# Both token tiles combined in one pass over eight banks, branch products kept in PSUM, router chain reordered

### Which function is being tuned?

```python
h = rmsnorm(x, norm_mix)
p = split_cols(h @ w_in)                       # 2048 x 11,496 columns
branches = stack([nsa(p), hgrn2(p), gla(p)])   # three mixers, each 256 x 512
proj = einsum('nbtw,nwd->nbtd', branches, w_branch)
merged = sum(sigmoid(merge_gate) * proj, axis=0)
x = x + merged @ w_out
h = rmsnorm(x, norm_ffn)
# router: best of 4 groups, best 2 of its 8 experts, weights from two softmaxes
for e in range(32):
    gate, up = split(h @ w_gate_up[e])         # 2048 -> 512 + 512
    y += (silu(gate) * up * combine[:, e]) @ w_down[e]
x = x + y
```

### What was edited?

- Branch stage: the product with the gate is written back into its PSUM bank, and `merged` is added to from there; `prod` is gone. `gate_used` is counted behind the multiply, `panel_read` behind the add (for n = 1, 2). `m_turn_pe` waits for `panel_read`.
- SP stores the gate panel `mg11` behind the load of `br02` instead of behind that of `br01`.
- `nsa_turn_dve` makes the position parts of `ax` first, then v = 0, counts `cmp_in`, then v = 1, then `vz` and `vcb`, and counts again. `cmp1_pe` waits for the first count at v = 0, for the second at v = 1.
- The last `wo` panel is added to x in two halves of 256 columns, and each half is turned by itself.
- ACT computes one unused square root ahead of the last squares.
- The first item's rows are chosen from `x_sb` itself, read with a step of four elements; its one-hot is multiplied by the norm's factor. `choose_rows` for later items waits for all adds of the item before.
- DVE works out ranks, tiles and items (L1825 to L1836) and the first `xt` before it waits for Exp and works out the routing weights.
- `combine` runs once per item, both tiles, eight matmuls into eight banks in two fours; DVE adds the eight. The next item's gate-up waits for the first add, whose bank it uses. Nothing is combined behind the loop, and DVE's loop starts at item 0.

```diff
@@ -193,8 +193,7 @@
-    prod = at("prod", [P, TT * 512], OV + 28 * K)
-    assert STG >= OV + 32 * K
+    assert STG >= OV + 28 * K
...
@@ -554,17 +553,21 @@
-                p3 = prod[:].rearrange("p (a b) -> p a b", a=TT)
-                dve.tensor_tensor(p3, s3, g3, ALU.mult).then_inc(S("panel_read"), 1)
+                dve.tensor_tensor(s3, s3, g3, ALU.mult).then_inc(S("gate_used"), 1)
+                dve.wait_ge(S("gate_used"), b + 1)
+                dve.tensor_tensor(m, m, s3, ALU.add).then_inc(S("panel_read"), 1)
...
-                dve.tensor_tensor(m, m, p3, ALU.add).then_inc(S("gate_used"), 1)
-                dve.wait_ge(S("gate_used"), b + 1)
...
-            dve.tensor_tensor(xs, src[:].rearrange("p (a b) -> p a b", a=TT), xs, ALU.add).then_inc(S("panel_read"), 1)
+            s3 = src[:].rearrange("p (a b) -> p a b", a=TT)
+            if c < 3:
+                dve.tensor_tensor(xs, s3, xs, ALU.add).then_inc(S("panel_read"), 1)
+            else:
+                dve.tensor_tensor(xs[:, :, 0:256], s3[:, :, 0:256], xs[:, :, 0:256], ALU.add).then_inc(S("last_half"), 1)
+                dve.tensor_tensor(xs[:, :, 256:512], s3[:, :, 256:512], xs[:, :, 256:512], ALU.add).then_inc(S("panel_read"), 1)
...
@@ -640,7 +643,7 @@
-        pe.wait_ge(S("gate_used"), 9 + c)
+        pe.wait_ge(S("panel_read"), FIRST_B + 9 + c)
...
@@ -664,8 +667,14 @@
-        pe.wait_ge(S("panel_read"), FIRST_O + c + 1)
-        turn_pe(pe, x_sb, "r", (2 * c, 2 * c + 1), 2)
+        if c < 3:
+            pe.wait_ge(S("panel_read"), FIRST_O + c + 1)
+            turn_pe(pe, x_sb, "r", (2 * c, 2 * c + 1), 2)
+        else:
+            pe.wait_ge(S("last_half"), 1)
+            turn_pe(pe, x_sb, "r", (6,), 2)
+            pe.wait_ge(S("panel_read"), FIRST_O + 4)
+            turn_pe(pe, x_sb, "r", (7,), 2)
...
@@ -769,16 +778,21 @@
+        for v in range(2):
+            link(dve.tensor_copy(ax[:, v, :, 15], px[0][:, v * 32:(v + 1) * 32]))
+        for v in range(2):
+            kc = pn[:, 4 + v, :].rearrange("p (n l) -> p l n", l=16)
+            link(dve.tensor_copy(ax[:, v, 0:16, 0:15], kc[:, :, 0:15]))
+            ins = dve.tensor_copy(ax[:, v, 16:32, 0:15], kc[:, :, 1:16])
+            if v == 0:
+                ins.then_inc(S("cmp_in"), 1)
+            else:
+                link(ins)
...
-        for v in range(2):
-            kc = pn[:, 4 + v, :].rearrange("p (n l) -> p l n", l=16)
-            link(dve.tensor_copy(ax[:, v, 0:16, 0:15], kc[:, :, 0:15]))
-            link(dve.tensor_copy(ax[:, v, 16:32, 0:15], kc[:, :, 1:16]))
-            link(dve.tensor_copy(ax[:, v, :, 15], px[0][:, v * 32:(v + 1) * 32]))
...
-        dve.wait_ge(S("cmp_in"), V("cmp_in") + 1)
+        dve.wait_ge(S("cmp_in"), V("cmp_in") + 2)
...
@@ -786,8 +800,9 @@
+        if part == 0:
+            pe.wait_ge(S("cmp_in"), V("cmp_in") + v + 1)
...
-            pe.wait_ge(S("cmp_in"), V("cmp_in") + 1)
...
@@ -1438,8 +1453,8 @@
-    sums = [pj[1][:, 0:512], pj[1][:, 512:1024], px[2][:], px[3][:]]
-    last_sums = [pj[0][:, 0:512], pj[0][:, 512:1024], px[0][:], px[1][:]]
+    sums = [[(1, 0, px[1][:]), (0, 1, pj[1][:, 512:1024]), (0, 2, px[2][:]), (0, 3, px[3][:])],
+            [(0, 0, pj[1][:, 0:512]), (1, 1, pj[0][:, 0:512]), (1, 2, pj[0][:, 512:1024]), (1, 3, px[0][:])]]
...
@@ -1509,9 +1524,13 @@
+            if key == "br01":
+                old = ""
+            elif key == "br02":
+                old = "mg11"
...
-                sp.wait_ge(S("panel_read"), pi - 1)
+                sp.wait_ge(S("panel_read"), PI[old] + 1)
...
@@ -1560,10 +1579,11 @@
-        sp.wait_ge(S("summed"), (nov + NE) * 8)
+        sp.wait_ge(S("summed"), (nov + NE) * 8 + 5)
...
-            sp.wait_ge(S("summed"), (nov + NE) * 8 + c + 1)
+            if c:
+                sp.wait_ge(S("summed"), (nov + NE) * 8 + (5 + c))
...
@@ -1592,6 +1612,7 @@
+        act.activation(stat[:, 0:1], stat[:, 8:9], ACT.Sqrt)
...
@@ -1659,15 +1680,24 @@
-            if type(n) is not int or n > 1:
-                pe.wait_ge(S("y_ready"), n - 1)
...
+            pe.wait_ge(S("summed"), n * 8)
...
+        def choose_first_rows():
...
+            pe.wait_ge(S("oh_ready"), 1)
+            for tt in range(TT):
+                for c in range(4):
+                    mm = pe.matmul(pj[0][c * 32:(c + 1) * 32, 0:512], oh[:, tt, :],
+                                   x_sb[:, tt, c * 512:(c + 1) * 512].rearrange("p (q j) -> p j q", j=4),
+                                   start=tt == 0, stop=tt == TT - 1)
+            mm.then_inc(S("x_chosen"), 1)
...
@@ -1675,15 +1705,17 @@
-        def combine(n, tt):
...
-            for c in range(4):
-                pe.wait_ge(S("summed"), n * 8 + (4 * tt + c + 1))
-                mm = pe.matmul(sums[c], ohwt[c * 32:(c + 1) * 32, tt * P:(tt + 1) * P], yt[c * 32:(c + 1) * 32, :], start=True, stop=True)
-            mm.then_inc(S("combined"), 1)
+        def combine():
...
+            for four in sums:
+                for tt, c, bank in four:
+                    mm = pe.matmul(bank, ohwt[c * 32:(c + 1) * 32, tt * P:(tt + 1) * P], yt[c * 32:(c + 1) * 32, :], start=True, stop=True)
+                mm.then_inc(S("combined"), 1)
...
+            if peeled != 0:
+                pe.wait_ge(S("summed"), n * 8 + 1)
...
@@ -1702,9 +1734,6 @@
-                if s_ == 0 and peeled != 0:
-                    combine(n - 1, 1)
...
@@ -1726,16 +1755,13 @@
-            combine(n, 0)
-        choose_rows(0)
+            pe.wait_ge(S("xt_ready"), n + 2)
+            combine()
+        choose_first_rows()
...
-        nov = item_loop(pe, item_pe, 2)
-        pe.wait_ge(S("xt_ready"), nov + (NE + 1))
-        for c in range(4):
-            mm = pe.matmul(last_sums[c], ohwt[c * 32:(c + 1) * 32, P:2 * P], yt[c * 32:(c + 1) * 32, :], start=True, stop=True)
-        mm.then_inc(S("combined"), 1)
+        item_loop(pe, item_pe, 2)
...
@@ -1808,10 +1834,24 @@
-        dve.tensor_tensor(oh[:], over(C("slot4")[:, 0:SLOTS], 1, [P, TT, SLOTS]), first_e[:].to_broadcast([P, TT, SLOTS]),
-                          ALU.is_equal).then_inc(S("oh_ready"), 1)
+        for tt in range(TT):
+            ins = dve.tensor_scalar(oh[:, tt, :], C("slot4")[:, 0:SLOTS], first_e[:, tt, :], stat[:, 8 + tt:9 + tt], ALU.is_equal, ALU.mult)
+        ins.then_inc(S("oh_ready"), 1)
...
+        link(dve.tensor_tensor(above[:], rank[:].unsqueeze(3).to_broadcast([P, 3, NE, T // SLOTS - 1]),
...
+        link(dve.tensor_tensor(item[:], item[:], over(C("iota32"), 1, [P, TT, NE]), ALU.add))
+        turned_rows(0)
...
@@ -1822,19 +1862,6 @@
-        link(dve.tensor_tensor(above[:], rank[:].unsqueeze(3).to_broadcast([P, 3, NE, T // SLOTS - 1]),
...
-        link(dve.tensor_tensor(item[:], item[:], over(C("iota32"), 1, [P, TT, NE]), ALU.add))
-        turned_rows(0)
...
@@ -1856,15 +1883,9 @@
-        dve.memset(up[:], 0.0).then_inc(S("summed"), 4)
...
-        def add_rows(n, tt, sums=sums):
-            dve.wait_ge(S("combined"), n * 2 + (tt + 1))
-            for c in range(4):
-                xs = x_sb[:, tt, c * 512:(c + 1) * 512]
-                dve.tensor_tensor(xs, xs, sums[c], ALU.add).then_inc(S("summed"), 1)
...
-        def item_dve(n, first=False):
+        dve.memset(up[:], 0.0).then_inc(S("summed"), 8)
...
+        def item_dve(n):
...
@@ -1872,8 +1893,6 @@
-            if not first:
-                add_rows(n - 1, 1)
...
@@ -1885,10 +1904,12 @@
-            add_rows(n, 0)
-        item_dve(0, True)
-        nov = item_loop(dve, item_dve, 1)
-        add_rows(nov + (NE - 1), 1, last_sums)
+            for half, four in enumerate(sums):
+                dve.wait_ge(S("combined"), n * 2 + (half + 1))
+                for tt, c, bank in four:
+                    xs = x_sb[:, tt, c * 512:(c + 1) * 512]
+                    dve.tensor_tensor(xs, xs, bank, ALU.add).then_inc(S("summed"), 1)
+        item_loop(dve, item_dve)
...
```

18 lines of the change are left out of this document (9 added, 9 removed).

### What did one profiled run look like?

One profiled execution on the slowest core, in us unless ns is written; L12 is line 12 of the kernel. 1 busy time (PEld: TensorE's weight loads), 2 busy tenths in 40 slices (PEclk: granted clock), 3 DMA queues, 4 the chain that ended last, 5 costly groups with the idle time before them and its releaser, 6 DMA issues.

```text
span 1715.4 us, 26625 instructions
## 1 busy us (share of the span) xinstructions
PE 1378.8 (80%) x10701; PEld 880.8 (51%) x10701; DVE 606.1 (35%) x1088; ACT 508.3 (30%) x831; POOL 607.5 (35%) x468
## 2 busy tenths in 40 slices
PE   7999999999999989996866676667667666666665
PEld 7988887888887768873322222222222222222221
DVE  1561243457647555015322222232323132222322
ACT  5533554543453456434101010111111110101011
POOL 5876977697797888860000000000000000000000
PEclk9999999999999999997989988998988998999998
DMA  9844554444455479856999999999999999999997
GB/s 321 227 148 149 181 188 160 165 164 149 148 188 189 117 241 370 315 189 275 427 429 428 429 429 428 428 428 428 428 428 429 429 428 430 428 428 428 428 428 301
DMA packets 111493, 546.81 MB, mean 319 GB/s; under 512 B 21780, under 2 KB 24392, under 8 KB 86344
## 3 DMA queue, kind: packets, MB, share of 16 engines
q1 hardware_dynamic: 111176, 545.94, 80.2%
q10 hardware_dynamic: 256, 0.03, 0.0%
HBM read 537.53 MB, written 8.39 MB: 318 GB/s over the span
## 4 chain that ended last, share of the span: by engine, by line
DMA 45%; PE 43%; DVE 6%; ACT 2%; issue 2%; POOL 1%; SPq 0%; DVEq 0%; ACTq 0%
DMA ring<-in_w_gate_up 44%; PE pj L491 23%; PE pj L499 7%; PE px L1700 6%; PE px L1200 1%; DVE merged L560 1%; POOL wr L455 1%; PE pj L1724 1%; DVE st L1214 1%; DVE zb L1166 1%; PE px L993 1%; DVE wbuf L1135 1%; PE px L923 1%; PE px L637 1%; DVE rr L741 1%
## 5 line engine op out<-in xcount | busy, mean ns | idle before, releaser
L455 POOL TENSOR_TENSOR wr<-ring,wr 128x512 fp32r<-128x512 f32 (+1 forms) x458 | 603.7, 1343 | 154.6 <-ACT wr L450 149.4
L1700 PE MATMUL px<-ring,xt 128*32 128x256 f32 x4032 | 310.7, 458 | 194.8 <-DMA ring<-in_w_gate_up 192.6
L491 PE MATMUL pj<-wr,hr 128*128 128x512 f32 x1920 | 452.9, 393 | 0.8 <-issue 0.6
L491 PEld LDWEIGHTS pj<-wr,hr 128*128 128x128 f32 x1920 | 355.9, 188 | 78.0 <-issue 3.7
L450 ACT ACTIVATE wr<-ring 128x512 fp32r<-128x512 f32 (+1 forms) x464 | 277.3, 621 | 245.4 <-PE pj L491 169.6
L1700 PEld LDWEIGHTS px<-ring,xt 128*32 128x32 f32 x4032 | 133.6, 123 | 383.9 <-DMA ring<-in_w_gate_up 274.3
L1607 ACT ACTIVATE xg<-pj 128x512 f32<-128x512 f32 x33 | 19.7, 597 | 625.8 <-PE pj L1667 625.8
L1724 PE MATMUL pj<-ring,act_t 128*32 128x512 f32 x1024 | 122.4, 611 | 63.4 <-DVE act_t L1884 50.6
L1865 DVE TENSOR_TENSOR x_sb<-x_sb,pj 128x512 f32<-128x512 f32 x128 | 82.2, 684 | 203.0 <-PE px L1682 199.7
L499 PE MATMUL pj<-hr,wr 128*128 128x256 f32 x1104 | 142.1, 290 | 4.1 <-POOL wr L455 2.7
L499 PEld LDWEIGHTS pj<-hr,wr 128*128 128x128 f32 x1104 | 137.9, 194 | 5.9 <-ACT hr L1578 2.4
(11 more groups left out here) (339 smaller groups left out, 998.2 us busy)
## 6 DMA issues: line engine op xcount, KB each, us to landing
ring<-in_w_gate_up SPq DMA_DIRECT2D x126, 2048.0 KB, 27.1
ring<-in_w_down SPq DMA_DIRECT2D x64, 2048.0 KB, 22.3
ring<-in_w_in SPq DMA_DIRECT2D x41, 2048.0 KB, 7.9
ring<-in_w_out SPq DMA_DIRECT2D x8, 2048.0 KB, 9.6
ring<-in_w_branch SPq DMA_DIRECT2D x8, 1024.0 KB, 7.2
gsb<-gates_d SPq DMA_DIRECT2D x12, 512.0 KB, 6.4
ring<-in_w_branch SPq DMA_DIRECT2D x8, 512.0 KB, 6.8
ahead<-in_w_gate_up SPq DMA_DIRECT2D x2, 2048.0 KB, 7.5
```

Source lines behind the costliest of these rows:

```text
L455: e.tensor_tensor(half(lo), src, half(hi).bitcast(F32), ALU.subtract).then_inc(S(done), 1)
L491: mm = pe.matmul(bank[:, tt * 512:(tt + 1) * 512], a_(ah, tt), wu[wh], start=first and n == 0, stop=last and n == 2)
L1700: mm = pe.matmul(px[1][c * 32:(c + 1) * 32, 0:256], xt[:, j, s_ * 32:(s_ + 1) * 32], cols[:, :, c % 2 * 2:c % 2 * 2 + 2], start=s_ == 0 an ...
```

### How long did it take before?

| | us |
|---|---|
| median of 3 runs | 1717.98 (1717.13 to 1719.78) |
| the profiled execution | 1717.33 |
| its span in the trace | 1715.4 |
| PE busy | 1378.8 (80%) |
| DVE busy | 606.1 (35%) |
| ACT busy | 508.3 (30%) |
| POOL busy | 607.5 (35%) |
| HBM read | 537.53 MB |
| mean granted PE clock | 0.941 |

### Did it help?

The edit saved 1.2% of the run time.

| | before | after |
|---|---|---|
| median of the runs, us | 1718.88 (1717.13 to 1721.26) | 1698.75 (1697.10 to 1701.66) |
| the profiled execution | 1717.33 | 1700.03 |
| its span | 1715.4 | 1698.1 |
| GpSimd busy | 607.5 | 604.4 |
| VectorE busy | 606.1 | 590.0 |

The ratio is 0.9884, with an interval of 0.9864 to 0.9904. The forecast was 1698.8. The parts that make the sum were not all as forecast, so I go through the trace stage by stage and note how far each mark of PE (the start of one group of matmuls that both kernels have) has moved against the kernel before.

The account below looks back on a forecast made before the run. PE bounds time to the first expert matmul, weight bytes at 428 GB/s to about 1698, then a dependency chain. 7.5 + 1.4 + 6.0 + 3.3 + 0 + 1.0 = 19.2 off 1717.33, plus 0.65: 1698.8; range 1692 to 1705.

Parts of the forecast that it names:

- Compression stage: NSA stage ahead of cmp1: reordered VectorE list removes PE's 3.30 us gap and 2.8 us of lower clock; taken as 6.0.
- Branch stage: Product in PSUM removes a 5.87 us PE gap and 1.6 of lower clock, 7.5; moved mg11 store gives 1.4.
- gets no turn: Branch stage: a VectorE instruction with two SBUF inputs is blocked while GpSimd has a next one ready; add took 14.08 us.
- The second half of the claim: Branch stage: a VectorE instruction reading PSUM and one SBUF tile is not blocked; the add would take 1.23 us.
- In-place multiplication in PSUM: Branch stage: multiply bounded by 1.22 and 2.44 us, taken as 1.22; later bank release hidden with 3 us to spare.
- Router: Chain to the first expert: earlier logits, choosing without waiting for h, earlier item numbers; xt ready at 787.95 against 791.26, gain 3.3.
- faster gate-up: First expert's matmuls: up to 1.7 us more if PE's smaller gaps let the clock rise earlier.
- Rival C: Router: the 16-byte step doubles choosing, xt at 791.6 and the router gives nothing; 1702.4 us, chance 0.15.
- Rival B: Branch stage: second SBUF input is not the cause; add stays blocked or PE waits later, 7.5 us lost; 1706.3, chance 0.11.
- Iterations: Expert loop: PE starts the next item about 1.2 us later, covered by the full DMA queue; costed at 0.
- rival D: Expert iterations: sums make an item longer than its 29.4 us of weight loads; 1 us beyond gives 1727, chance 0.03.
- Tail: After the last down matmul: adds end 3.2 us earlier, but queued output stores take part back; ends 0.5 and 3.1, taken 1.0.

Follow-up runs that it names:

- the last series: Later runs in which the unaltered changed kernel was measured again beside the kernel before (1718.67): 1696.08 us, ratio 0.9871.
- the first series: Runs in which the changed kernel was first measured beside the kernel before: 1698.75 us, ratio 0.9884.
- fillers: Changed kernel plus unused TensorE matmuls into a free PSUM bank during the router chain's waits: 1695.62 us, ratio 0.9873.
- the plain order: Kernel with fillers, first rows chosen from x without the 16-byte step, which the four turns take instead: 1696.45 us, ratio 0.9867.

### Why was the prediction right or wrong?

**The sum.** 19.2 us were forecast and 17.3 came in the profiled pair. By the medians it was 20.1 beside the kernel before, and 22.6 in the last series (1718.67 to 1696.08). The range held. That the forecast fell on the median of the first series within 0.1 us is luck: against the sum the profiled execution lost 1.8 in the first norm, 1.6 in the router and 1.0 in the tail, and won 1.6 of clock, 0.4 in the branch stage and 0.3 in the compression.

**Compression stage: forecast 6.0, measured 6.3.** Right with its cause in the trace: the wait and the slow matmuls behind it went together, here and alone. The time of the part alone (3.8 us less, up to no change) neither confirms nor denies the size.

**Branch stage: forecast 8.9 for the two edits, measured 9.3; the reason was wrong in part.** The prediction said that an add with two SBUF inputs gets no turn while GpSimd always has a next instruction ready. One side of it held: with the product in PSUM no add was ever held, in ten profiles (1.22 each), and adds of two SBUF tiles took up to 2.4 us where they were not held. The step that failed is "gets no turn" as the cause of the 14.08 us. The store's move alone removed them, and in the profile of the compression stage alone they were missing with neither edit, both times with GpSimd's splits as dense as before. Every hold seen had SBUF work on VectorE and GpSimd back to back, but the runs do not show what else it takes. The prediction priced the store at 1.4 because it took the hold as removed by the other edit; the prices are not additive. The one thing that the two together give over either alone is some 1.4 to 2.2 us of the stretch (74.2 against 75.6 and 76.4), the late split and the small waits.
The second half of the claim failed too: an instruction with one SBUF tensor is not safe. TENSOR_SCALAR was held 8.74 us, and the kernel before had one of 4.59 us that I had not read.
The Trainium skill, "SBUF — State Buffer", "Who interferes with whom", has the loser wait for one instruction. The ordinary case agrees: 0.67 to 1.23 us instead of 0.16, at most about one GpSimd split of 1.3 more. The 9.41, 8.74 and 14.08 us do not; there the measurement decides.

**In-place multiplication in PSUM: right.** 1.23 us between the bounds 1.22 and 2.44, and the later release of the bank was hidden.

**Router: forecast 3.3; the mechanism right, 3.2 in five profiles of the part, 1.65 in that of the result.** The step that failed is that the logits keep their 1.89 us. In the profile of the result they took 3.29. A shorter chain does not bring the fall forward each time: the five other profiles with the router part and without fillers have 1.89, and two profiles with the old router have 3.27 and 3.37. What the new order changes is that nothing hides the fall any more, as PE no longer waits for h behind it. The 1.6 to 2.0 us of faster gate-up, which the prediction named as possible and left out of the sum, came in every profile of the part but one: with the plain order it took 9.16, under a clock of 0.78 and 0.88.

**Rival C: the operation does double, the price was wrong.** The prediction doubled the 3.64 us that belong to the low clock. The step's pace does not depend on the clock, so the doubling is from 1.9 to 3.8 and shows only where the clock is up. The Trainium skill, "SBUF — State Buffer", "Specifications (TRN2)", with its 16-byte lines that want two hits each for full bandwidth, has a penalty for such a step. At full clock the runs show it (3.79 against 1.94); at the lower clock it is 3.81 against 3.64, and the measurement decides.

**Rival B fell for the branch stage, and came true elsewhere.** "Another VectorE instruction is blocked for microseconds in a new place" was named as what would make me wrong. It happened in the first norm, for 1.8 us, in one of the two profiles of this kernel. The place is not quite new: the 4.59 us of the kernel before stood there, and PE did not wait for them.

**Iterations: right at 0**; rival D did not show, as the weights went on arriving at 428 to 429 GB/s. **Tail: forecast 1.0, measured 0.05.** The adds did end 3.3 us sooner. The term that was mis-sized is the second megabyte behind the first: the prediction costed it with 2.4 us at 428 GB/s; in the trace the 2 MB ran at 304 to 385 GB/s from 1690 to 1696, and the last stores took 2.5 times as long to issue and nearly twice as long to land (medians). Small stores, each behind its add, bring 1.5 us in the trace, where the forecast had seen 1.0 in the earlier adds.

### What carries over to other kernels?

Where GpSimd works through a backlog without a gap, keep what others wait for off VectorE's SBUF inputs (PSUM or ScalarE). In the first norm that removed the hold from the trace and bought nothing in the median. A hold of many microseconds in one profile can be missing in the next execution of the same code, so look for it in a second profile before it is priced, and don't add up two edits that each remove it. A chain that is shortened until it waits for nothing also loses what hid its slower executions. When adds at the end come closer together, store each piece as it is ready: the output queue is the next in line.
